# The products of a row of weights taken in turn over the two PSUM banks of a tile

## The chip, the cores and the metric

The kernel runs on one core of one Trainium2 chip. The metric is device time in microseconds of one execution. The kernel before takes 2224.1 us (median of three runs, 2220.75 to 2228.17). All times in the trace are counted from the start of the span.

## The reference

The function runs two residual networks of width 1024, one after the other, on 512 tokens; the first has 256 context tokens beside them. The first has one latent-attention layer and one gated-linear-attention layer, each modulated by a condition. The second has two layers, and each ends in the feed-forward block to which most of the change belongs:

```python
def conv_ffn(x, w_up, w_conv, b_conv, w_down):
    h = causal_dwconv(x @ w_up, w_conv, b_conv)     # 1024 -> 2 x 2816, three taps over the tokens
    gate, val = jnp.split(h, 2, axis=-1)
    return (jax.nn.silu(gate) * val) @ w_down

def shortconv_mixer(p, w_conv, b_conv):             # p = y @ od_w_in, 1024 -> 3 x 1024
    bg, cg, hx = jnp.split(p, 3, axis=-1)
    return bg * causal_dwconv(cg * hx, w_conv, b_conv)
```

The halves `gate` and `val` of the first, and `cg` and `hx` of the second, meet element by element, so the kernel computes matching 128 columns of both in one tile.

## The kernel before

**Products.** Activations lie with the features in the partitions and the tokens in the free dimension. For precision each float32 matrix product is made of three fp32r products: with weights and activations split into a rounded high part and a remainder, high x high, high x low and low x high are added in PSUM. `product` (L473) issues the three; `linear` (L480) does so for each row of 128 input features k, and, if the tile has two ranges of columns (`BOTH`: 0 to 512 and 512 to 768), first the three products of one range and then the three of the other. PSUM is used as four tiles of two banks, and columns 0 to 511 and 512 to 1023 of a tile lie in different banks.

**Tiles of two parts.** An up tile (`("up", l, f, j)`, L779: layer l, half f, 11 tiles j each, 44 in all) has 16 weight tiles of 128 x 128: eight for part 0 (`gate`) and eight for part 1 (`val`). `linear` is called once per part: 24 products into the first bank, then 24 into the second. A ch tile (`("ch", m)`, eight of them) does the same for `cg` and `hx`; after each follows a bg tile with eight weight tiles. After tile 0 of the first half of a layer, and after ch 0, the products of a norm run (`norm`, L493). Each half of a feed-forward block ends with eight dn tiles of 11 weight tiles.

**Weights.** `Plan` (L107 on) lists all weight tiles in the order in which the output tiles use them and cuts the list into packs of eight. An up tile begins on the first of a pack, so it has two whole packs. SyncE loads packs into five buffers `raw`. ScalarE rounds a pack to `whi` (L839), and GpSimd subtracts to get `wlo` (L1230); both have three buffers (`CONV = 3`, L26), used in turn. ScalarE may overwrite a buffer when the last output tile that uses the pack in it is done. It converts at two places of its own order (`convert`, L821): before it waits for an output tile, and, for up, ch, dn and od tiles (`EAGER`, L28), right after that wait. The two conditions that hold it back are

```python
if s >= CONV and plan.last[("split", s - CONV)] > n:          # L827
    break
...
    ac.wait_ge(sem("psum"), plan.last[("split", s - CONV)] + 1)   # L838
```

where `n` is the output tile reached and the semaphore `psum` counts finished output tiles. TensorE waits for a pack when it first takes a weight tile of it (`weights`, L464, the wait at L469). It also waits, per row k, until the low part of the activations is there (semaphore `lo`), and before a tile until the earlier user of its PSUM slot is read out (`tile`, L450).

**Around it.** VectorE scales a finished up tile by the norm, ScalarE and VectorE make the convolution, the SiLU and the product, and split the result again for the dn tiles. `Ahi`, `Alo`, `Bhi`, `Blo` are the split inputs of the up and ch tiles; for ch 0 their last rows are made while the tile runs.

Of the kernel before, what the change touches and what calls it, by code (L numbers as in the profile page):

```python
# [8 lines left out]
D, T, TC = 1024, 512, 256  # L9
N = T + TC  # L10
P = 128
KD = D // P
# [46 lines left out]
SAT, HAT, _at, _hat = {}, {}, 0, 0  # L59
# [262 lines left out]
def build(nc, a):  # L322
    fp32, fp22 = mybir.dt.float32, mybir.dt.float32r
    ALU, ACT, AX = mybir.AluOpType, mybir.ActivationFunctionType, mybir.AxisListType
    plan = PLAN
# [3 lines left out]
    def sem(name):  # L329
        if name not in sems:  # L330
            sems[name] = ctx.enter_context(nc.semaphore("s_" + name))
        return sems[name]
# [13 lines left out]
    with ctx:  # L346
        PS = [ctx.enter_context(nc.psum_tensor(f"ps{i}", [P, 1024], fp32)) for i in range(BANKS2)]
# [18 lines left out]
        V, Ohi = place(8704, "V", [TN, D]), place(14848, "Ohi", [KD, N], fp22)  # L366
        Olo = place(2560, "Olo", [KD, N], fp22)
# [13 lines left out]
        Ahi, Alo = place(20992, "Ahi", [KD, N], fp22), place(27136, "Alo", [KD, N], fp22)  # L381
# [26 lines left out]
        Bhi, Blo = place(14336, "Bhi", [KD, T], fp22), place(18432, "Blo", [KD, T], fp22)  # L408
# [38 lines left out]
        def _(pe):  # L447
# [11 lines left out]
            def done(last):  # L459
                last.then_inc(sem("psum"), 1)  # L460
# [3 lines left out]
            def weights(key, i, n=P):  # L464

                w = plan.first[plan.index[key]] + i
                s, j = w // UT, w % UT
                if s > seen[0]:
                    pe.wait_ge(sem("wlo"), s + 1)  # L469
                    seen[0] = s  # L470
                return (x[:, s % CONV, j * P:j * P + n] for x in (whi, wlo))

            def product(out, stat, mov, first, last):  # L473

                (sh, sl), (mh, ml) = stat, mov
                nc.tensor.matmul(out, sh, mh, start=first, stop=False)  # L476
                nc.tensor.matmul(out, sh, ml, start=False, stop=False)  # L477
                return nc.tensor.matmul(out, sl, mh, start=False, stop=last)  # L478

            def linear(key, hi, lo, k_at, ready, cols, offset=0, ks=None, col0=0):  # L480

                ps = PS[plan.slot[plan.index[key]]]
                ks = ks or list(range(plan.count[plan.index[key]]))
                for i, k in enumerate(ks):
                    if ready is not None:
                        pe.wait_ge(sem("lo"), ready + i)
                    w = tuple(weights(key, offset + i))
                    for c0, c1 in cols:
                        last = product(ps[:, col0 + c0:col0 + c1], w, (hi[:, k_at + k, c0:c1], lo[:, k_at + k, c0:c1]),
                                       i == 0, i == len(ks) - 1)  # L490
                return last

            def norm(name):  # L493
# [29 lines left out]
            BOTH, XO = [(0, T), (T, N)], [(0, T)]  # L523
# [37 lines left out]
            for t in range(TN):  # L561
                ps = tile(("v", t))
                for half in range(2):
                    for k in range(2):
                        w = tuple(weights(("v", t), 8 * k + 4 * half, 512))
                        tok = tuple(x[:, 3 + k, t * P:(t + 1) * P] for x in (Chi, Clo))
                        last = product(ps[:, 512 * half:512 * half + 512], tok, w, k == 0, k == 1)
# [34 lines left out]
            for u in range(NU):  # L602
                p, q, i = u // (2 * TN), u // 2 % TN, u % 2
# [4 lines left out]
                ps = tile(("PT", u))  # L608
# [14 lines left out]
            for m in range(8):  # L623
                ps = tile(("l0", m))
                for k in range(KD):
                    pe.wait_ge(sem("ol"), k + 1)
                    w = tuple(weights(("l0", m), k))
                    for c0, c1 in BOTH:
                        last = product(ps[:, c0:c1], w, (Ohi[:, k, c0:c1], Olo[:, k, c0:c1]), k == 0, k == KD - 1)
                done(last)  # L630

            for i in range(20, 23):
# [23 lines left out]
            for h in range(GH):  # L656
                tile(("gk", h))
                done(linear(("gk", h), Ahi, Alo, 0, None, BOTH))
                for l in range(8):
                    for t in here(GV_AT, l):  # L660
                        ps = tile(("gv", h, t))
# [76 lines left out]
            for w in range(3):  # L738
                for j in SX_AT[w]:
                    s5_in(j)  # L740
                ps = tile(("mv", w))
# [37 lines left out]
            def ffn(l):  # L779
                for f in range(2):  # L780
                    for j in range(FH):
                        tile(("up", l, f, j))
                        for part in range(2):
                            last = linear(("up", l, f, j), *((Ahi, Alo) if l else (Bhi, Blo)), 0, SAT[f"ffn{l}"] + 1, XO, offset=KD * part,
                                          ks=list(range(KD)), col0=T * part)
                        done(last)
                        if f == j == 0:
                            norm(f"ffn{l}")
                    for m in range(8):
                        tile(("dn", l, f, m))  # L790
                        done(linear(("dn", l, f, m), Fhi, Flo, 0, SAT[f"act{l}{f}"] + 1, XO))

            ffn(0)
            for m in range(8):
                tile(("ch", m))
                for part in range(2):
                    last = linear(("ch", m), Ahi, Alo, 0, SAT["mix1"] + 1, XO, offset=KD * part,
                                  ks=list(range(KD)), col0=T * part)
                done(last)
                if m == 0:  # L800
                    norm("mix1")
                tile(("bg", m))
                done(linear(("bg", m), Ahi, Alo, 0, None, XO))
# [1104 lines left out]
```

## Time and profile before

| | us |
|---|---|
| median of three runs | 2224.1 |
| the profiled execution | 2220.24 |
| its span, first to last instruction | 2218.5 |
| TensorE busy (matmuls) | 1969.7 |
| TensorE busy (weight loads, beside them) | 1590.9 |
| VectorE busy | 1167.7 |
| ScalarE busy | 890.8 |
| GpSimd busy | 695.8 |

The profile is of one execution. Busy times of the engines lie beside one another. Matmuls are pipelined: the time given for one runs past the start of the next, so the rate is read from the distance between starts, not from the length of one. The granted clock is the share of its full speed that TensorE's clock was given: 1.00 is 2.4 GHz, 0.50 is 1.2 GHz; its mean over the span is 0.948.

### The profile page before, as it was taken

How to read it: one execution, taken by the hardware profiler on the slowest of the kernel's cores; microseconds unless marked ns; L12 is line 12 of the kernel's file. 1: busy time of each engine (PE TensorE's matmuls, PEld its weight loads, DVE VectorE, ACT ScalarE, POOL GpSimd, SP SyncE). 2: the span in 40 equal slices, each digit the busy share in tenths (PEclk: the TensorE clock that was granted, in tenths of full speed). 3: DMA queues.
4: the chain of work that ended last, by engine and by line, in shares of the span. 5: the costliest groups of instructions: out<-in, count | busy, mean ns of one | idle time of the engine just before them, and what ended most of it. 6: DMA issues, size and time to landing. Idle time of an engine off the chain costs nothing.

```text
span 2218.5 us, 27597 instructions
## 1 busy us (share of the span) xinstructions
PE 1969.7 (89%) x10708; PEld 1590.9 (72%) x10708; DVE 1167.7 (53%) x1647; ACT 890.8 (40%) x1213; POOL 695.8 (31%) x310
## 2 busy tenths in 40 slices
PE   5999999998797887975782999999999999999996
PEld 4887777777585776854571788788778878878875
DVE  5124676662475956758799345225543563522542
ACT  4344566562344354452331444224432334423432
POOL 0221011112023224122236344344444443444432
PEclk9999999999897988988896999999999999999998
DMA  7221111121311011112120233233233232223321
GB/s 272 60 65 53 41 58 49 67 74 53 115 48 48 29 38 32 36 43 81 48 67 21 75 95 96 84 105 95 85 96 95 86 97 84 95 87 95 98 92 48
DMA packets 47122, 166.80 MB, mean 75 GB/s; under 512 B 5488, under 2 KB 5616, under 8 KB 46992
## 3 DMA queue, kind: packets, MB, share of 16 engines
q1 hardware_dynamic: 45360, 162.03, 22.8%
q10 hardware_dynamic: 1632, 3.01, 0.4%
q8 instruction: 86, 1.41, 0.3%
q14 instruction: 44, 0.36, 0.0%
HBM read 162.92 MB, written 2.10 MB: 74 GB/s over the span
## 4 chain that ended last, share of the span: by engine, by line
PE 73%; DVE 19%; ACT 4%; issue 2%; DMA 1%; POOL 0%; SPq 0%; ACTq 0%; DVEq 0%
PE ps L476 20%; PE ps L477 19%; PE ps L478 19%; PE ps L582 4%; PE ps L595 3%; DVE ex L1246 3%; PE ps L611 2%; DVE sq L1246 2%; DVE hf L1252 2%; DVE tmp L1246 1%; ACT ex L856 1%; DVE acc L1246 1%; PE ps L510 1%; DVE wS L1655 1%; ACT sq L856 1%
## 5 line engine op out<-in xcount | busy, mean ns | idle before, releaser
L1230 POOL TENSOR_TENSOR wlo<-raw,whi 128x1024 fp32r<-128x1024 f32 x251 | 608.3, 2437 | 1247.8 <-ACT whi L839 1247.7
L839 ACT ACTIVATE whi<-raw 128x1024 fp32r<-128x1024 f32 x251 | 257.6, 1056 | 627.3 <-PE ps L478 623.5
L476 PE MATMUL ps<-Ahi,whi 128*128 128x512 f32 (+1 forms) x784 | 314.7, 401 | 26.8 <-DVE mod L1246 9.5
L477 PE MATMUL ps<-Alo,whi 128*128 128x512 f32 (+1 forms) x784 | 310.2, 396 | 0.0
L478 PE MATMUL ps<-Ahi,wlo 128*128 128x512 f32 (+1 forms) x784 | 307.6, 392 | 0.0
L1246 DVE TENSOR_TENSOR ps<-ps,rstd 128x1024 f32<-128x1024 f32 (+1 forms) x60 | 69.7, 1161 | 257.0 <-PE ps L478 223.2
L476 PEld LDWEIGHTS ps<-Ahi,whi 128*128 128x128 f32 x784 | 151.9, 194 | 69.2 <-issue 16.0
L476 PE MATMUL ps<-Fhi,whi 128*128 128x512 f32 x416 | 166.4, 400 | 13.9 <-DVE Flo L1246 13.9
L478 PEld LDWEIGHTS ps<-Ahi,wlo 128*128 128x128 f32 x784 | 151.4, 193 | 32.6
L477 PEld LDWEIGHTS ps<-Alo,whi 128*128 128x128 f32 x784 | 152.1, 194 | 30.2 <-issue 0.5
L1252 DVE SCALAR_TENSOR_TENSOR cv<-ps,vec,cv 128x511 f32<-128x511 f32 (+1 forms) x176 | 131.9, 749 | 71.2 <-ACT cv L856 66.6
L477 PE MATMUL ps<-Flo,whi 128*128 128x512 f32 x416 | 164.6, 396 | 0.0
L478 PE MATMUL ps<-Fhi,wlo 128*128 128x512 f32 x416 | 162.9, 392 | 0.0
L1246 DVE TENSOR_TENSOR X<-ps,X 128x512 f32<-128x512 f32 x48 | 33.2, 693 | 207.7 <-PE ps L478 207.7
L477 PE MATMUL ps<-Blo,whi 128*128 128x512 f32 x352 | 138.6, 394 | 0.0
L476 PE MATMUL ps<-Bhi,whi 128*128 128x512 f32 x352 | 138.4, 393 | 0.0
L478 PE MATMUL ps<-Bhi,wlo 128*128 128x512 f32 x352 | 136.7, 388 | 0.0
L582 PE MATMUL ps<-K,Q 128*128 128x256 f32 (+1 forms) x320 | 114.5, 472 | 2.7 <-ACT sq L856 1.5
L476 PEld LDWEIGHTS ps<-Fhi,whi 128*128 128x128 f32 x416 | 78.5, 189 | 39.0 <-DVE Flo L1246 21.6
L856 ACT ACTIVATE sq<-sq,small 128x768 f32<-128x768 f32 (+1 forms) x96 | 76.2, 794 | 69.6 <-DVE small L1393 69.3
L478 PEld LDWEIGHTS ps<-Fhi,wlo 128*128 128x128 f32 x416 | 78.7, 189 | 17.9
L477 PEld LDWEIGHTS ps<-Flo,whi 128*128 128x128 f32 x416 | 78.9, 190 | 15.2
(258 smaller groups left out, 3909.3 us busy)
## 6 DMA issues: line engine op xcount, KB each, us to landing
raw<-in_units SPq DMA_DIRECT2D x299, 512.0 KB, 3.7
X<-in_xT SPq DMA_DIRECT2D x4, 512.0 KB, 9.4
out_xT<-X SPq DMA_DIRECT2D x8, 256.0 KB, 2.1
CX<-in_ctxT SPq DMA_DIRECT2D x4, 256.0 KB, 10.0
masks<-in_masks ACTq DMA_DIRECT2D x1, 512.0 KB, 6.8
acc<-in_rope ACTq DMA_DIRECT2D x1, 384.0 KB, 3.0
gmw<-in_gmw ACTq DMA_DIRECT2D x1, 384.0 KB, 2.9
bs<-in_bs ACTq DMA_DIRECT2D x1, 384.0 KB, 3.6
```

What stands on the lines that cost most here:

```text
L476: nc.tensor.matmul(out, sh, mh, start=first, stop=False)
L477: nc.tensor.matmul(out, sh, ml, start=False, stop=False)
L478: return nc.tensor.matmul(out, sl, mh, start=False, stop=last)
L510: last = nc.tensor.matmul(ps[g:g + 32, m * P:(m + 1) * P], cnd[:, k, :], raw[:, c % RAW, k * P:(k + 1) * P], start=k < 4, stop=k >= 4)
L582: last = nc.tensor.matmul(ps[:, o0:o0 + c1 - c0], Q[:, p % 2, i, q * P:(q + 1) * P], K[:, p % 2, i, c0:c1], start=True, stop=True)
L595: last = nc.tensor.matmul(ps[64 * i:64 * i + 64, 0:P], V[:, t, h * HV:(h + 1) * HV], PT[:, i, n * P:(n + 1) * P], start=n == 0, stop=n == ...
L611: last = nc.tensor.transpose(ps[:, n * P:(n + 1) * P], Pr[:, u % 3, n * P:(n + 1) * P], ident[:, :])
L839: nc.scalar.activation(whi[:, s % CONV, :], raw[:, c % RAW, :], ACT.Copy).then_inc(sem("whi"), 1)
L856: do(nc.scalar.activation(out, in_, f, scale=scale, **kw), sem_name)
L1230: nc.gpsimd.tensor_tensor(wlo[:, s % CONV, :], raw[:, plan.unit_at[("split", s)] % RAW, :], whi[:, s % CONV, :].bitcast(fp32), ALU.subtrac ...
L1246: do(TTi(out, x, y, op), s)
L1252: do(STTi(out, x, sc, y, op0, op1), s)
```

## The change

`in_turn` takes a list of parts, each with its piece of PSUM, its weights and its activations. It issues the high x high products of all parts, then the high x low ones, then the low x high ones. `linear` and the loop of the l0 tiles use it for the column ranges of a row; with one range its order is the order of `product`. `two_parts` replaces the two calls of `linear` for up and ch tiles: for each row k it takes one weight tile of each part and issues the six products in turn over the two banks. The plan, the packs, the buffers and the other engines' programs are untouched.

```diff
+            def in_turn(parts, first, last):
+
+                for out, (sh, _), (mh, _) in parts:
+                    nc.tensor.matmul(out, sh, mh, start=first, stop=False)
+                for out, (sh, _), (_, ml) in parts:
+                    nc.tensor.matmul(out, sh, ml, start=False, stop=False)
+                for out, (_, sl), (mh, _) in parts:
+                    end = nc.tensor.matmul(out, sl, mh, start=False, stop=last)
+                return end
+
             def linear(key, hi, lo, k_at, ready, cols, offset=0, ks=None, col0=0):
...
                     w = tuple(weights(key, offset + i))
-                    for c0, c1 in cols:
-                        last = product(ps[:, col0 + c0:col0 + c1], w, (hi[:, k_at + k, c0:c1], lo[:, k_at + k, c0:c1]),
-                                       i == 0, i == len(ks) - 1)
+                    last = in_turn([(ps[:, col0 + c0:col0 + c1], w, (hi[:, k_at + k, c0:c1], lo[:, k_at + k, c0:c1]))
+                                    for c0, c1 in cols], i == 0, i == len(ks) - 1)
+                return last
+
+            def two_parts(key, hi, lo, ready):
+
+                ps = PS[plan.slot[plan.index[key]]]
+                for k in range(KD):
+                    pe.wait_ge(sem("lo"), ready + k)
+                    w = [tuple(weights(key, KD * part + k)) for part in (0, 1)]
+                    last = in_turn([(ps[:, T * part:T * part + T], w[part], (hi[:, k, 0:T], lo[:, k, 0:T]))
+                                    for part in (0, 1)], k == 0, k == KD - 1)
                 return last
...
                         tile(("up", l, f, j))
-                        for part in range(2):
-                            last = linear(("up", l, f, j), *((Ahi, Alo) if l else (Bhi, Blo)), 0, SAT[f"ffn{l}"] + 1, XO, offset=KD * part,
-                                          ks=list(range(KD)), col0=T * part)
-                        done(last)
+                        done(two_parts(("up", l, f, j), *((Ahi, Alo) if l else (Bhi, Blo)), SAT[f"ffn{l}"] + 1))
...
                 tile(("ch", m))
-                for part in range(2):
-                    last = linear(("ch", m), Ahi, Alo, 0, SAT["mix1"] + 1, XO, offset=KD * part,
-                                  ks=list(range(KD)), col0=T * part)
-                done(last)
+                done(two_parts(("ch", m), Ahi, Alo, SAT["mix1"] + 1))
```

## Rows read from the trace of the kernel before

**Rows 1.** The page's busy times, shares of the span and numbers of instructions.
```profile
PE 1969.7 (89%) x10708; PEld 1590.9 (72%) x10708; DVE 1167.7 (53%) x1647; ACT 890.8 (40%) x1213; POOL 695.8 (31%) x310
```
**Rows 2.** The page's chain that ended last, shares of the span by engine.
```profile
PE 73%; DVE 19%; ACT 4%; issue 2%; DMA 1%; POOL 0%; SPq 0%; ACTq 0%; DVEq 0%
```
**Rows 3.** One stretch of up tiles: length, busy us per engine, clock, DMA share, GB/s.
```profile
1455.00:1564.00 109.00, 109.00 (x478) 89.44 (x477) 47.99 (x60) 42.12 (x53) 47.83 (x20) 1.00 0.32 97
```
**Rows 4.** Timeline of TensorE, one up tile: start, length, instruction [idle before <- releaser].
```profile
1323.86 0.39 PE L476 MATMUL ps<-Bhi,whi 128*128 128x512 f32 x1
...
1329.13 0.39 PE L478 MATMUL ps<-Bhi,wlo 128*128 128x512 f32 x1
1329.36 0.39 PE L476 MATMUL ps<-Bhi,whi 128*128 128x512 f32 x1
```
**Rows 5.** Timeline of TensorE after a long wait for weights, in a mu tile.
```profile
1136.67 0.76 PE L476 MATMUL ps<-Ahi,whi 128*128 128x512 f32 x1 [5.61 <-POOL wlo L1230]
1137.23 0.63 PE L477 MATMUL ps<-Alo,whi 128*128 128x512 f32 x1
1137.66 0.63 PE L478 MATMUL ps<-Ahi,wlo 128*128 128x512 f32 x1
...
1140.99 0.40 PE L477 MATMUL ps<-Alo,whi 128*128 128x512 f32 x1
```
**Rows 6.** Timeline of TensorE, one row of weights with two column ranges.
```profile
129.74 0.40 PE L476 MATMUL ps<-Hhi,whi 128*128 128x512 f32 x1
...
130.44 0.28 PE L476 MATMUL ps<-Hhi,whi 128*128 128x256 f32 x1
...
130.79 0.40 PE L476 MATMUL ps<-Hhi,whi 128*128 128x512 f32 x1
```
**Rows 7.** Timelines of ScalarE and GpSimd after the same up tile began.
```profile
1324.14 2.01 ACT L839 ACTIVATE whi<-raw 128x1024 fp32r<-128x1024 f32 x2 [6.17 <-PE ps L478]
1325.28 4.80 POOL L1230 TENSOR_TENSOR wlo<-raw,whi 128x1024 fp32r<-128x1024 f32 x2 [6.20 <-ACT whi L839]
```
**Rows 8.** Timelines of GpSimd and TensorE, the first weights of the kernel.
```profile
49.05 2.42 POOL L1230 TENSOR_TENSOR wlo<-raw,whi 128x1024 fp32r<-128x1024 f32 x1 [48.54 <-ACT whi L839]
51.62 0.77 PE L476 MATMUL ps<-Hhi,whi 128*128 128x512 f32 x1 [3.50 <-POOL wlo L1230]
...
55.53 0.40 PE L476 MATMUL ps<-Hhi,whi 128*128 128x512 f32 x1
```
**Rows 9.** Timeline of TensorE after two shorter waits.
```profile
62.83 0.80 PE L476 MATMUL ps<-Hhi,whi 128*128 128x512 f32 x1 [2.99 <-DVE Hlo L1252]
...
65.74 0.39 PE L478 MATMUL ps<-Hhi,wlo 128*128 128x512 f32 x1
...
999.18 0.47 PE L476 MATMUL ps<-ghi,whi 128*128 128x512 f32 x1 [1.85 <-POOL wlo L1230]
999.49 0.40 PE L477 MATMUL ps<-glo,whi 128*128 128x512 f32 x1
```
**Rows 10.** One stretch of the gated-attention stage; columns as in rows 3.
```profile
861.40:867.70 6.30, 5.23 (x20) 4.67 (x21) 4.60 (x6) 3.13 (x8) 3.23 (x3) 0.50 0.00 0
```
**Rows 11.** Timelines of TensorE and GpSimd where the first norm follows an up tile.
```profile
1280.13 0.39 PE L477 MATMUL ps<-Blo,whi 128*128 128x512 f32 x1
1280.45 4.78 POOL L1230 TENSOR_TENSOR wlo<-raw,whi 128x1024 fp32r<-128x1024 f32 x2 [5.82 <-ACT whi L839]
```
**Rows 12.** Timelines of TensorE and GpSimd in tile ch 0.
```profile
1639.47 0.39 PE L476 MATMUL ps<-Ahi,whi 128*128 128x512 f32 x1
1640.89 5.20 POOL L1230 TENSOR_TENSOR wlo<-raw,whi 128x1024 fp32r<-128x1024 f32 x2 [5.15 <-ACT whi L839]
...
1647.48 0.50 PE L476 MATMUL ps<-Ahi,whi 128*128 128x512 f32 x1 [2.60 <-DVE Alo L1252]
```
**Rows 13.** Timelines of GpSimd and TensorE before tile ch 3.
```profile
1689.03 4.78 POOL L1230 TENSOR_TENSOR wlo<-raw,whi 128x1024 fp32r<-128x1024 f32 x2 [8.09 <-ACT whi L839]
1693.11 0.39 PE L476 MATMUL ps<-Ahi,whi 128*128 128x512 f32 x1
```

More of the change, by code:

```diff
@@ L627, in _ @@
                     w = tuple(weights(("l0", m), k))
-                    for c0, c1 in BOTH:
-                        last = product(ps[:, c0:c1], w, (Ohi[:, k, c0:c1], Olo[:, k, c0:c1]), k == 0, k == KD - 1)
+                    last = in_turn([(ps[:, c0:c1], w, (Ohi[:, k, c0:c1], Olo[:, k, c0:c1])) for c0, c1 in BOTH],
+                                   k == 0, k == KD - 1)
                 done(last)
```

## The prediction

> **What bounds the kernel now.** I read the page's busy times first, then its chain of waits, then the stages by stretches, then single instructions around one tile. TensorE is busy 1969.7 of 2218.5 us [rows 1], and it holds 73% of the chain that ended last [rows 2]: the end is set by the stream of products, so a microsecond taken from or added to that stream moves the end by a microsecond. In the up stages nothing else shows: in 109 us of up tiles TensorE is busy for all 109.00 us at full clock, in 478 products, 0.228 us each, while VectorE, ScalarE and GpSimd have work for 48, 42 and 48 us [rows 3]. There is no idle time to win back there. The change can act on the spacing of the products, or on what they wait for.
>
> **The order over the two banks.** Every product loads its weights anew, 10708 loads for 10708 matmuls [rows 1], so the number of instructions stays. What could shrink is the time from one product to the next. Inside a part all products add into one bank. The tile shown starts at 1323.86; at 1329.36 begins its 25th product, the first of part 1 and the first into the other bank, and it follows its predecessor by 0.23 us [rows 4], the mean of the stage. Changing bank is neither quicker nor slower than staying, so I price the alternation at 0. The other end is the spacing of the columns alone: at half clock two such products start 0.43 us apart [rows 5], half of which is 0.215, so at most 0.228 - 0.215 = 0.013 us for each of 52 x 48 = 2,496 products (44 up tiles, 8 ch tiles), 32 us. The Trainium skill (TensorE: Matmul & The Clock Gate, Back-to-back issue gap) spaces isolated products of 512 columns by N/2.4 + 2.5 ns, 216 ns; an alternation that reached it would take, as an estimate, 30 us off the sum below.
>
> The tiles with columns 0 to 512 and 512 to 768 (c, gate0, kr, Q, K, l0, r, gk: 51 tiles with 280 rows of weights) keep their weights and their waits; only six products change places. Today a row takes 0.70 + 0.35 = 1.05 us [rows 6] with one change of bank in the middle and one at its end. I take 0. The bound is again the columns alone, 0.97 us (three times 0.215 and three times half of it), 0.08 x 280 = 23 us; a loss is not to be seen, since the 256-column products, each with its weight load, already follow one another in 0.35 / 3 = 0.12 us. Tiles with one column range issue the same products in the same order as before: 0.
>
> **The wait that is added.** This is where I put the time. An up tile has 16 weight tiles, in two packs of eight; part 0 uses the first pack and part 1 the second. Now part 0 runs alone for 24 products, about 5.5 us, before anything needs the second pack. After the change the first row already takes one weight tile of each pack, so the wait for the second pack's `wlo` stands before the tile's first product, and all 48 products queue behind it. The converted packs have three buffers. The second pack of tile n goes where the first pack of tile n-1 was, and ScalarE frees that on the semaphore of tile n-1's last product. The plan is not touched, so this stays. The trace shows it: tile n-1 gives way to n at 1323.86, ScalarE's two conversions start at 1324.14, released by the products, and GpSimd's two `wlo` run from 1325.28, 4.80 us together [rows 7]. The first of the two is tile n's second pack: ready at 1325.28 + 2.40 = 1327.68. From the end of a `wlo` to the product that waited for it takes 0.15 us (49.05 + 2.42 = 51.47, product at 51.62) [rows 8]. So the first product moves from 1323.86 to 1327.83: **3.97 us of idle TensorE per tile**, in place of a wait that 5.5 us of part 0 covered.
>
> Nothing shortens it: ScalarE converts that pack first, the moment the tile ends, and GpSimd is free. And nothing else becomes late: the other engines' 48 us in ten tiles only get more room.
>
> **The clock.** TensorE then stands still for nearly 4 us in every tile. After the idle stretches of that size in this trace it comes back at half clock. After 3.50 us the next 12 products take from 51.62 to 55.53, 3.91 us against 2 x 1.05 = 2.10 [rows 6, 8]: 1.81 lost. After 5.61 us of waiting for `wlo`, ten products take 4.32 us against 2.28: 2.04 lost, with 0.43 us steps in it [rows 5]. After 2.99 us it is eight products in 2.91 us against 1.52, 1.39 lost; after 1.85 us the clock holds, and the first step is 0.31 instead of 0.23, 0.08 lost [rows 9]. I take 2.04: that row is the same wait (a product of whole 512-column rows on GpSimd's `wlo`), followed by an undisturbed stream as here. The ends are 0.08 (clock never falls) and 3.15, half of the 6.3 us at half clock in a stretch where TensorE idles for another 6.30 - 5.23 = 1.07 us [rows 10]. The Trainium skill (TensorE: Matmul & The Clock Gate, HAM oscillation — how this bites in real kernels) describes a kernel that waits for data between bursts and comes back throttled in every one, with some 1.67 us throttled each time, so about 0.84 lost. The rows agree that the clock falls, not on the price; by the page's price the sum below would be, as an estimate, 52 us lower.
>
> **The sum**, on the profiled execution's 2220.24 us (0.17% under the median of 2224.1):
> - Up tiles that pay in full: in the first half of each layer the tiles 2 to 10, in the second half all 11 (tile 0 there follows a dn tile that holds the needed buffer to its end): 2 x 20 = 40 tiles x (3.97 + 2.04) = 240.4.
> - Tile 1 of each layer's first half: the norm's products stand between, and the first product takes effect only at 1280.13 - 0.23 = 1279.90. `wlo` is done at 1280.45 + 2.39 = 1282.84, product at 1282.99: 3.09 + 2.04 = 5.13, twice: 10.3 [rows 11]. Tile 0 there: 0, as its second pack waits for a tile that ended a whole ev or od tile earlier.
> - ch 0: `wlo` at 1640.89 + 2.60 = 1643.49, product at 1643.64 instead of 1639.47: 4.17 + 2.04. But today ch 0 also waits 2.60 us for the last piece of `Alo` [rows 12] and restarts for 0.08. With six products per row of weights instead of three that piece is reached after twice the time, when it is there: -2.68. Net 3.5.
> - ch 1 to 7: a bg tile lies between, so both packs are converted beside it, but the second is done at 1689.03 + 4.78 = 1693.81, product at 1693.96 instead of 1693.11 [rows 13]: 0.85 + 0.08, seven times: 6.5. Today part 0 hides it.
>
> Together 260.7 us: 2220.24 + 260.7 = **2481 us**, 12% slower. With 1.39 per fall of the clock it is 2453.
>
> **The rivals.**
> - *The clock holds.* 0.08 in place of 2.04, 43 times: 84 us less, 2397. For it: up tiles are dense streams, and after 1.85 us the clock held. Against it: every longer idle stretch in [rows 5, 8, 9] brought half clock. Chance 0.08.
> - *The clock stays down longer*, 3.15 each: 48 us more, 2529. For it: [rows 10]. Against it: that stretch has another wait in it, and the up tile has 11 us of unbroken products. Chance 0.06.
> - *Alternating banks does speed the products*, by the bound of 32 + 23 = 55 us, and the wait is paid as well: 2426. For it: 0.228 is above 0.215. Against it: the bank step in [rows 4]. Chance 0.07.
> - *Faster*: the alternation gives those 55 us, and the second pack is in time: 2165. It decides at the point where an up tile's wait is under 48 x 0.013 = 0.6 us; that needs `wlo` 3.3 us sooner, and the conversion cannot start before the previous tile ends. Chance 0.02.
> - *The change does nothing*: neither wait nor gain, 2220. It would take a free buffer that the plan doesn't have. Chance 0.01.
>
> **How the numbers follow.** The forecast, with falls of the clock between 1.39 and a little over 2.04 us (2453 to 2490), has 0.76. To hold 8 in 10 the range goes down to the fast-alternation case and a little over its own top: 2412 to 2500. A difference of 0.3%, 7 us, is about what a measurement of this kernel tells from none; only the last two rivals lie within it or beyond it on the fast side, so faster 0.02, same 0.01, slower 0.97.
>
> **What would show it.** In the trace after: TensorE idle before the first product of each up tile, nearly 4 us each, released by GpSimd's `wlo`, some 43 times; up tiles 17 us apart in place of 11; half clock at the start of each; VectorE, ScalarE and GpSimd busy for the same total. The steps inside a tile should still be 0.228 us on the mean at full clock; 0.215 would show the alternation. The prediction is wrong if `wlo` of the second pack starts before the previous tile ends, or if the products come back at full clock. The least certain term is the fall of the clock: 88 of the 261 us.

## The result and the profile after

The changed kernel takes 2470.07 us (median of four runs, 2464.36 to 2476.96), the kernel before in the same comparison 2222.43 us (2217.19 to 2228.17). The ratio is 1.1115, with a 95% interval of 1.1074 to 1.1156: 11% slower. The forecast was 2481 us with a range of 2412 to 2500. The profiled execution took 2464.36 us with a span of 2462.5 us, 244.0 us longer than the span of before. One of the six executions of the last kernel below took 3954.79 us, where the others took 2201 to 2210; it is counted in that kernel's median and left out of its ratio.

First the page: busy times with shares of the span and numbers of instructions, the granted clock in 40 slices, and the shares of the chain that ended last.

```profile
PE 2055.1 (83%) x10708; PEld 1641.6 (67%) x10708; DVE 1167.7 (47%) x1647; ACT 890.4 (36%) x1213; POOL 692.0 (28%) x310
...
PEclk9999999998979988979698989889999989998898
...
PE 69%; DVE 17%; ACT 6%; issue 4%; POOL 3%; DMA 1%; SPq 0%; ACTq 0%; DVEq 0%
```

Beside [rows 1] nothing was added: the same instructions on every engine, and the same busy time on VectorE, ScalarE and (within 4 us) GpSimd. TensorE is busy for 85.4 us more with the same 10708 products, so some of them run slower, and its share of the span still falls from 89% to 83%, so it also stands still. GpSimd, 0% of the chain in [rows 2], now holds 3% of it.

Next TensorE's waits, grouped by the line that waited and the releaser (us in total, times, longest).

```profile
PE ps L483 <- DVE cv L1265: 104.9, 28, 3.8
PE ps L483 <- POOL wlo L1243: 70.4, 25, 5.6
```

And one stretch of ten up tiles; columns as in [rows 3].

```profile
1518.80:1685.70 166.90, 129.42 (x481) 101.70 (x481) 49.81 (x62) 44.07 (x56) 46.95 (x21) 0.88 0.21 63
```

In [rows 3] 478 products took 109.00 us at full clock; here 481 take 166.90 us, 37.5 us of it idle, and the clock has a mean of 0.88. The other engines do the same work as there, spread over half as much time again. One restart shows both losses (TensorE, ScalarE, GpSimd and VectorE, timelines; "x2" is two instructions in one line).

```profile
1298.82 0.63 PE L487 MATMUL ps<-Bhi,wlo 128*128 128x512 f32 x2
1303.19 1.19 PE L483 MATMUL ps<-Bhi,whi 128*128 128x512 f32 x2 [3.75 <-POOL wlo L1243]
1304.18 1.05 PE L485 MATMUL ps<-Blo,whi 128*128 128x512 f32 x2
1305.03 1.05 PE L487 MATMUL ps<-Bhi,wlo 128*128 128x512 f32 x2
...
1307.59 0.99 PE L487 MATMUL ps<-Bhi,wlo 128*128 128x512 f32 x2
1308.41 0.62 PE L483 MATMUL ps<-Bhi,whi 128*128 128x512 f32 x2
1308.88 0.40 PE L485 MATMUL ps<-Blo,whi 128*128 128x512 f32 x1
...
1299.56 2.00 ACT L852 ACTIVATE whi<-raw 128x1024 fp32r<-128x1024 f32 x2 [8.86 <-PE ps L487]
...
1300.69 4.68 POOL L1243 TENSOR_TENSOR wlo<-raw,whi 128x1024 fp32r<-128x1024 f32 x2 [11.90 <-ACT whi L852]
...
1302.33 3.10 DVE L1265 SCALAR_TENSOR_TENSOR cv<-ps,vec,cv 128x511 f32<-128x511 f32 x4 [1.55 <-ACT cv L869]
```

The last product of a tile starts at 1298.82 + 0.23 = 1299.05. ScalarE converts from 1299.56, GpSimd makes two `wlo` from 1300.69, the first done at about 1300.69 + 2.34 = 1303.03, and the next tile's first product starts at 1303.19. That is the order of [rows 7], with the product now behind it. Then pairs start 0.85 us apart, half clock, until they are back at 0.47. This restart is at half clock from its first product on. In the most frequent kind the first products run at full clock and the fall comes some products later:

```profile
1320.58 0.71 PE L483 MATMUL ps<-Bhi,whi 128*128 128x512 f32 x2 [3.75 <-DVE cv L1265]
1321.12 0.62 PE L485 MATMUL ps<-Blo,whi 128*128 128x512 f32 x2
1321.58 0.67 PE L487 MATMUL ps<-Bhi,wlo 128*128 128x512 f32 x2
1322.05 1.05 PE L483 MATMUL ps<-Bhi,whi 128*128 128x512 f32 x2
1322.90 1.05 PE L485 MATMUL ps<-Blo,whi 128*128 128x512 f32 x2
```

The releaser needs care. Of the up tiles' waits the profile puts 28 down to `cv` of VectorE, and the rest to GpSimd's `wlo`. VectorE's row begins at 1302.33 and holds four instructions of 0.78 us, the first of which ends at 1303.1, within 0.1 us of `wlo`. From these rows alone either could be the one that released the product; the experiments decide it.

Where the 244.0 us lie, by distances between starts of products:

| | us |
|---|---|
| idle ahead of 42 up tiles, mean 3.88 (a normal step taken off) | 162.9 |
| lost inside these 42 tiles against 48 products at 0.229 us, mean 1.66 | 69.9 |
| ch 2 to 7: 0.84 of idle time and some 0.09 behind it, each | 5.6 |
| ch 0, net of the waits for `Alo` that are gone | 2.3 |
| first up tile of the second layer: waits for `Alo` that are gone | -1.3 |
| rows with two column ranges, 280 x 0.007 | 2.0 |

Together 241.4 us. The other 2.6 us are the balance of small differences elsewhere, each within some 2 us. Ch 1 does not wait: the products of the norm stand between it and ch 0, `wlo` is done at 1779.47 + 4.78 = 1784.25, and its first product starts at 1784.42 right behind the one before it (TensorE's line of ch 1, then GpSimd's, then TensorE's line of ch 2).

```profile
1784.42 0.67 PE L483 MATMUL ps<-Ahi,whi 128*128 128x512 f32 x2
1779.47 4.78 POOL L1243 TENSOR_TENSOR wlo<-raw,whi 128x1024 fp32r<-128x1024 f32 x2 [11.45 <-ACT whi L852]
1801.80 0.71 PE L483 MATMUL ps<-Ahi,whi 128*128 128x512 f32 x2 [0.67 <-POOL wlo L1243]
```

### The profile page after: what moved, and what is told of

It reads as the page before. It is cut to its first block, busy times and chain, and to the rows that moved or that the text cites. A ratio compares the mean times of both kernels' runs of the same rounds, so it can differ in the third digit from the quotient of the medians.

```text
span 2462.5 us, 27597 instructions
## 1 busy us (share of the span) xinstructions
PE 2055.1 (83%) x10708; PEld 1641.6 (67%) x10708; DVE 1167.7 (47%) x1647; ACT 890.4 (36%) x1213; POOL 692.0 (28%) x310
## 4 chain that ended last, share of the span: by engine, by line
PE 69%; DVE 17%; ACT 6%; issue 4%; POOL 3%; DMA 1%; SPq 0%; ACTq 0%; DVEq 0%
PE ps L483 18%; PE ps L487 17%; PE ps L485 17%; PE ps L601 4%; POOL wlo L1243 3%; PE ps L614 2%; DVE ex L1259 2%; PE ps L630 2%; ACT whi L852 2%; DVE sq L1259 1%; DVE cv L1265 1%; DVE hf L1265 1%; DVE tmp L1259 1%; PE ps L476 1%; PE ps L478 1%
## 5 line engine op out<-in xcount | busy, mean ns | idle before, releaser
L483 PE MATMUL ps<-Ahi,whi 128*128 128x512 f32 (+1 forms) x784 | 283.4, 422 | 108.9 <-DVE cv L1265 52.4
L485 PE MATMUL ps<-Alo,whi 128*128 128x512 f32 (+1 forms) x784 | 275.2, 411 | 0.0
L487 PE MATMUL ps<-Ahi,wlo 128*128 128x512 f32 (+1 forms) x784 | 274.5, 410 | 0.0
L483 PE MATMUL ps<-Bhi,whi 128*128 128x512 f32 x352 | 124.8, 439 | 77.8 <-DVE cv L1265 52.4
L485 PEld LDWEIGHTS ps<-Alo,whi 128*128 128x128 f32 x784 | 157.4, 205 | 35.1 <-issue 0.2
L483 PEld LDWEIGHTS ps<-Bhi,whi 128*128 128x128 f32 x352 | 73.4, 214 | 102.4 <-DVE cv L1265 58.0
L487 PE MATMUL ps<-Bhi,wlo 128*128 128x512 f32 x352 | 121.0, 428 | 0.0
L485 PE MATMUL ps<-Blo,whi 128*128 128x512 f32 x352 | 120.8, 427 | 0.0
```

Of the source, the lines that this page charges most:

```text
L487: end = nc.tensor.matmul(out, sl, mh, start=False, stop=last)
```

## Experiments

Two theories stood at the start. One: the time is the wait for the second pack and the fall of the clock behind it, and the order over the banks is worth nothing. The rival: the alternation itself changes the speed of the products, for better or worse, and hides in the sum.

**The wait without the alternation.** The kernel before, with each up and ch tile made to take one weight tile of each pack before its first product.

```diff
                         tile(("up", l, f, j))
+                        tuple(weights(("up", l, f, j), 0))
+                        tuple(weights(("up", l, f, j), KD))
...
                 tile(("ch", m))
+                tuple(weights(("ch", m), 0))
+                tuple(weights(("ch", m), KD))
```

> The kernel before, with one thing added: at the start of each up and ch tile TensorE takes a weight tile of both packs, so it waits for the second pack's wlo before the first product; the order of all products and the banks is that of before. If the added wait is the cause, this is as slow as the changed kernel: 2470 us, 2455 to 2485, with 3.9 us of idle before 43 tiles and half clock after most. If the order over the banks is the cause, 2222 us. If both share it, in between.

Measured: 2479.27 us, ratio 1.1151 (1.1119 to 1.1183). The waits of TensorE:

```profile
PE ps L476 <- DVE cv L1256: 108.1, 28, 3.9
PE ps L476 <- POOL wlo L1234: 75.9, 27, 5.6
```

Ten up tiles and a half, columns as in [rows 3], and then one restart in TensorE's timeline:

```profile
1515.50:1690.00 174.50, 135.92 (x494) 106.73 (x493) 53.38 (x66) 45.22 (x57) 46.94 (x20) 0.85 0.21 64
```
```profile
1295.36 0.59 PE L476 MATMUL ps<-Bhi,whi 128*128 128x512 f32 x1 [3.85 <-POOL wlo L1234]
```

The products are in the old order, and the whole slowdown is there, with the same two lines of waits. The ratios of this kernel and of the changed one, 1.1151 and 1.1115, have intervals that overlap. In the two profiled executions the span is 11 us longer here: the idle stretch is 0.11 us longer (4.02 against 3.91 between starts, some 5 us over 42 tiles; perhaps because the two waits here stand one behind the other, which was not tested), and the time lost inside the 42 tiles sums to 81 us instead of 69.9, while the stages ahead of the up tiles are 6.5 us shorter, 2 of them the rows with two column ranges.

**The alternation without the wait.** The changed kernel, with the weight tiles of both parts listed row by row in the plan, so that the first pack serves rows 0 to 3 of both parts and the second rows 4 to 7. Nothing else changes; the second pack is again needed only halfway through the tile.

```diff
+        def both_parts(name, m0, m1):
+            return [(name, k, m) for k in range(KD) for m in (m0, m1)]
...
-                         ktiles(f"up{l}", f * FH + j) + ktiles(f"up{l}", 2 * FH + f * FH + j))
+                         both_parts(f"up{l}", f * FH + j, 2 * FH + f * FH + j))
...
-            tile(("ch", m), [("ch", m + 1)], ktiles("oin", 8 + m) + ktiles("oin", 16 + m))
+            tile(("ch", m), [("ch", m + 1)], both_parts("oin", 8 + m, 16 + m))
...
-                    w = [tuple(weights(key, KD * part + k)) for part in (0, 1)]
+                    w = [tuple(weights(key, 2 * k + part)) for part in (0, 1)]
```

> The changed kernel, with the weight tiles of both parts listed in the order of use (row 0 of part 0, row 0 of part 1, row 1 ...), so that the first pack holds rows 0 to 3 of both parts and the second pack is needed after 24 products, as before. Banks are still taken in turn. If the wait on the second pack is the cause: 2222 + 2 for the rows of two column ranges (0.007 us x 280) - 3 for ch 0, about 2221 us, with steps of 0.229 us. If TensorE waits for VectorE's reads of PSUM (the profile of after names the cv instructions as releaser for 105 us), nothing changes: 2470. If alternating banks speeds the products and only the wait hid it: 2190 or less, with steps under 0.22 us.

Measured: 2222.77 us, ratio 0.9982 (0.9963 to 1.0002). What is left of the waits for `wlo` at the line with the first product of a row, and two stretches of up tiles:

```profile
PE ps L486 <- POOL wlo L1246: 11.7, 4, 5.6
```
```profile
1470.00:1570.00 100.00, 100.00 (x431) 80.98 (x430) 47.77 (x59) 40.59 (x51) 43.05 (x18) 1.00 0.33 95
2020.00:2120.00 100.00, 100.00 (x439) 82.05 (x438) 42.92 (x54) 37.92 (x48) 43.06 (x18) 1.00 0.31 95
```

The slowdown is gone, the line of waits on `cv` with it, and TensorE is busy throughout. In the second stretch a product takes 100 / 439 = 0.228 us, as in [rows 3]: 0.228 in turn over two banks, 0.228 in one bank. (The first stretch has 0.232; more on that at the end.) The waits named "cv" were waits for the pack: `cv` is computed as before here, and nothing waits.

**The same plan with the old order.** The plan of the last experiment, the products of a row bank by bank everywhere, in the tiles with two column ranges too.

```diff
-                    last = in_turn([(ps[:, T * part:T * part + T], w[part], (hi[:, k, 0:T], lo[:, k, 0:T]))
-                                    for part in (0, 1)], k == 0, k == KD - 1)
+                    for part in (0, 1):
+                        last = product(ps[:, T * part:T * part + T], w[part], (hi[:, k, 0:T], lo[:, k, 0:T]),
+                                       k == 0, k == KD - 1)
```

> As the run with mixed packs, but in every row the three products of one bank first and then the three of the other (the order of before, in up, ch and the tiles of two column ranges). Against the run with mixed packs this is the order over banks alone. If the order is worth nothing: the same time within 0.3%, steps of 0.229 us in up tiles, and 1.053 us for a row of two column ranges against 1.060. If alternation gains: slower than the mixed run by up to 33 us.

Measured: 2221.48 us, ratio 0.9989 (0.9974 to 1.0003). The two orders lie within each other's intervals. So the alternation gives nothing that can be measured in the up tiles; with intervals of some 4 us either way, the totals could hide 0.002 us for each of its 2,496 products. In the rows with two column ranges, where the trace is finer than the total, it costs a little: 1.053 us a row in the old order, here and before, and 1.060 in turn, as in the kernel after the change (TensorE's timeline, one row of weights and the start of the next):

```profile
129.96 0.51 PE L483 MATMUL ps<-Hhi,whi 128*128 128x512 f32 x2
130.31 0.52 PE L485 MATMUL ps<-Hlo,whi 128*128 128x512 f32 x2
130.66 0.52 PE L487 MATMUL ps<-Hhi,wlo 128*128 128x512 f32 x2
131.02 0.51 PE L483 MATMUL ps<-Hhi,whi 128*128 128x512 f32 x2
```

**The clock by itself.** To split the loss into idle time and slow clock, TensorE is kept at work in the wait: 16 extra products (13 where the norm's stand between) ahead of a tile, written to the piece of PSUM that the tile's first product overwrites. Nothing is left out.

```diff
+                late = key[1] == 0 if key[0] == "ch" else (key[2], key[3]) != (0, 0)
+                if late:
+                    pe.wait_ge(sem("lo"), ready)
+                    sh, _ = weights(key, 0)
+                    for _ in range(16 if key[0] == "ch" or key[2:] != (0, 1) else 16 - 3):
+                        nc.tensor.matmul(ps[:, 0:T], sh, hi[:, 0, 0:T], start=True, stop=True)
```

> The changed kernel, but in the tiles that wait TensorE spends the wait on 16 products (13 after a norm) with the first pack's first weight tile, whose result the tile's first product overwrites: 3.66 us of work in 3.9 us of waiting. The wait itself stays. If the excess inside the tiles (1.66 us on the mean of 42) is the fall of the clock: 2470 - 43 x 1.6 = 2401 us and full clock in the up stages. If the excess comes from the restart or the new order instead: 2470 us.

Measured: 2399.96 us, ratio 1.0796 (1.0766 to 1.0826). Waits, and a stretch of up tiles:

```profile
PE ps L483 <- POOL wlo L1249: 19.4, 35, 5.6
```
```profile
1518.00:1660.00 142.00, 140.41 (x604) 112.40 (x603) 50.38 (x62) 44.66 (x57) 46.13 (x20) 1.00 0.22 67
```

The clock stays at 1.00, the time lost inside the tiles falls from 69.9 to 3.3 us, and the kernel is 70 us faster than the changed one although it does some 680 products more. The delay is there as before, only filled. So the fall of the clock costs 70 us, what the table above has for it, and the delay of the second packs and the small terms the other 178 of the 248 us.

**Part 1 three rows behind part 0.** The second pack is needed 9 products later, about 2.1 us, so about 1.9 us of wait stay: does the clock hold?

```diff
+                for step in range(KD + 3):
+                    rows = [(part, step - 3 * part) for part in (0, 1) if 0 <= step - 3 * part < KD]
...
+                    got = [(part, k, tuple(weights(key, KD * part + k))) for part, k in rows]
+                    for (a, b) in [(0, 0), (0, 1), (1, 0)]:
+                        for part, k, s in got:
+                            last = nc.tensor.matmul(ps[:, T * part:T * part + T], s[a], (hi, lo)[b][:, k, 0:T],
+                                                    start=k == 0 and a == b == 0, stop=k == KD - 1 and a == 1)
```

> The changed kernel with part 1 three rows behind part 0: nine products of part 0 stand before the second pack is needed, and from there the two banks are taken in turn. If the wait is a fixed point in time (the second pack's wlo, 3.88 us after the products of the last tile give way), the idle time per tile falls by the nine products, 3.88 - 9 x 0.229 = 1.82 us: 2222 + 43 x 1.9 = 2304 us if the clock holds, 2375 if it falls as before. If each tile pays a fixed price for taking two packs at once, 2470.

Measured: 2301.52 us, ratio 1.0348 (1.0317 to 1.038). The waits of part 1, and a stretch of up tiles:

```profile
PE ps L512 <- POOL wlo L1247: 71.6, 43, 1.7
```
```profile
1480.00:1600.00 120.00, 104.64 (x449) 83.30 (x448) 47.75 (x59) 40.54 (x51) 42.60 (x18) 1.00 0.28 83
```

43 waits of up to 1.7 us (1.87 between starts, a normal step taken off), and the clock is at 1.00: a tile takes 12.95 us, 11 and the wait, with 0.08 us lost at each restart, the value of [rows 9]. The waits now all carry the name of `wlo`, though a `cv` ends within 0.1 us of it here too: ahead of the product at 1502.56 `wlo` is done at 1502.42 and the first `cv` at 1502.46.

**Part 1 six rows behind.** The same edit with 6 for 3: the second pack is needed after 18 products, 4.1 us.

> As before with part 1 six rows behind: 18 products, 4.12 us, are more than the 3.88 us of the wait. If the wait is a fixed point in time, nothing is left of it: 2222 us, and full clock in the up stages. If what counts is that both packs are in use for most of the tile, most of the 248 us stay.

Measured: 2224.54 us, ratio 1.0 (0.998 to 1.002). A stretch of up tiles:

```profile
1460.00:1570.00 110.00, 110.00 (x482) 90.06 (x481) 48.45 (x61) 42.60 (x54) 47.88 (x20) 1.00 0.32 96
```

No idle time: 4.1 us of part 0 cover the 3.9 us of the conversion. With the lag at 0, 3 and 6 rows the kernel goes from 2470 over 2302 to 2225 us.

**A fourth converted buffer.** The change as it is, with four buffers for converted packs and, in the same memory, three for loaded ones.

```diff
-RAW, CONV = 5, 3
+RAW, CONV = 3, 4
```

> The changed kernel with four buffers for converted packs, and three instead of five for loaded ones to make room. If the wait is for the buffer that the last tile still uses, the second pack is converted one tile earlier and the up tiles have no idle time: 2222 us, if three load buffers cost nothing elsewhere, up to 2260 if they do. If the wait comes from the length of the conversion itself or from PSUM, 2470.

Measured: 2263.05 us, ratio 1.0176 (1.0145 to 1.0206). The wait for loads (DMA), and a stretch of up tiles:

```profile
PE ps L529 <- DMA raw<-in_units: 26.6, 13, 3.6
```
```profile
1320.00:1430.00 110.00, 110.00 (x481) 89.90 (x480) 53.36 (x66) 49.28 (x61) 47.85 (x20) 1.00 0.33 96
```

The second pack of an up tile now has a buffer before the previous tile ends, and the wait is gone without any change to the order: it was the buffer, held to the previous tile's last product. The 40 us that remain, a little more than expected, come earlier: the first up tile starts at 1309.9 instead of 1268.1, and from there to the end this kernel takes as long as before (949.8 against 950.4 us). TensorE waits for the loads in one line 26.6 us, where the same line of before has 10.4:

```profile
PE ps L510 <- DMA raw<-in_units: 10.4, 5, 3.8
```

So they are most likely the price of two load buffers fewer; three load buffers with three converted ones, which would show it, were not run.

**A version faster than both.** With the mixed plan in hand, the waits that remain in the up and dn stages are those for the last rows of `Flo`, the split result that the dn tiles read. The first dn tile meets them; a second dn tile has rows ready meanwhile. So the rows of the first two dn tiles (and of the first two od tiles) are interleaved, on top of the plan with the old order.

```diff
+DN_TURN = ([(0, k) for k in range(8)] + [(1, k) for k in range(5)] + [(0, k) for k in range(8, FH)]
+           + [(1, k) for k in range(5, FH)])
+OD_TURN = [(0, k) for k in range(5)] + [(1, k) for k in range(5)] + [(0, k) for k in range(5, 8)] + [(1, k) for k in range(5, 8)]
...
+            def turned(key, turn, ready):
+
+                ps = [tile((*key, m)) for m in (0, 1)]
+                rows = 1 + max(k for _, k in turn)
+                for i, (m, k) in enumerate(turn):
+                    pe.wait_ge(sem("lo"), ready + k)
+                    last = product(ps[m][:, 0:T], tuple(weights((*key, 0), i)), (Fhi[:, k, 0:T], Flo[:, k, 0:T]),
+                                   k == 0, k == rows - 1)
+                    if k == rows - 1:
+                        done(last)
```

> A version meant to beat both. Base: mixed packs with the old order of the products. In ch 0, rows taken for two parts reach the last row of activations later, and a wait of 2.6 us is gone. The same is done where dn 0 and od 0 wait for their last rows: dn 0 takes rows 0 to 7, then dn 1 rows 0 to 4, then dn 0 rows 8 to 10, then the rest of dn 1; od 0 and od 1 likewise with five rows each. Tile dn 0 and od 0 take 4 and 5 us longer than their neighbours today. If the late rows are all there is to that: 2221 - 4 x 4 - 5 = 2200 us, 1% under the kernel before. If VectorE or ScalarE then hold the later tiles, the gain is smaller or nil, 2215 to 2222.

Measured: 2210.83 us, ratio 0.994 (0.9921 to 0.9958): faster, by less than expected. TensorE's timeline shows the two places.

```profile
1399.20 0.51 PE L498 MATMUL ps<-Fhi,whi 128*128 128x512 f32 x1 [1.89 <-DVE Flo L1296]
...
1774.80 0.47 PE L498 MATMUL ps<-Fhi,whi 128*128 128x512 f32 x1 [3.41 <-issue]
```

A row that I had taken for early is late too (1.89 us here, four such waits in all), and TensorE stands for 3.41 us ahead of the first od tile; I read this as the second od tile's slot in PSUM, which is claimed ahead of the first one's products. The next version changes both: the turn of the dn tiles begins with seven rows of the first tile and six of the second, that of the od tiles with six and six, and the second tile is opened only at its first product.

```diff
-DN_TURN = ([(0, k) for k in range(8)] + [(1, k) for k in range(5)] + [(0, k) for k in range(8, FH)]
-           + [(1, k) for k in range(5, FH)])
+DN_TURN = ([(0, k) for k in range(7)] + [(1, k) for k in range(6)] + [(0, k) for k in range(7, FH)]
+           + [(1, k) for k in range(6, FH)])
...
-                ps = [tile((*key, m)) for m in (0, 1)]
+                ps = [tile((*key, 0)), None]
...
+                    ps[m] = ps[m] if ps[m] is not None else tile((*key, m))
```

> The version of the last run with its order mended by its trace. There TensorE still stood for 1.9 to 2.0 us in each of the four dn stages, since the low parts of rows 7 to 10 all come after the last up tile, so row 7 is late too; and 3.4 us before od 1, whose PSUM tile was taken too early. Now dn 0 takes rows 0 to 6, dn 1 rows 0 to 5, then the rest; od 0 and od 1 rows 0 to 5 each, and the second tile is opened when it is first used. If these waits are on the path: 11 us and a fall or two of the clock less than the 2211 us of the last run, 2198. If something else sets the end there, 2211 stays.

Measured: 2204.6 us, ratio 0.9914 (0.9887 to 0.994), 0.9% faster than the kernel before, though not the 2198 that was expected. The waits for `Flo`, before and here, and the page's busy times:

```profile
PE ps L476 <- DVE Flo L1246: 13.9, 12, 2.8
PE ps L498 <- DVE Flo L1297: 2.8, 1, 2.8
```
```profile
PE 1966.4 (89%) x10708; PEld 1597.0 (73%) x10708; DVE 1166.8 (53%) x1647; ACT 890.5 (40%) x1213; POOL 695.5 (32%) x310
```

Before, TensorE waited 13.9 us for `Flo`, 12 times; now once. From the last product ahead of a half's dn tiles to the first behind them, three of the four halves take 60.67 us, against 64.6 to 65.5 in the mixed plan with the old order: 264 products in 265 steps of 0.229, without a stop. The gain of this step lies there. The od tiles got 1 us slower by it, 48.81 against 47.84 us in the last version: the 3.41 us ahead of them are gone, but the one wait for `Flo` that is left stands here, and behind it the products come back at half clock, 0.43 us apart.

```profile
1775.09 0.80 PE L498 MATMUL ps<-Fhi,whi 128*128 128x512 f32 x1 [2.78 <-DVE Flo L1297]
1775.68 0.63 PE L499 MATMUL ps<-Flo,whi 128*128 128x512 f32 x1
1776.11 0.63 PE L500 MATMUL ps<-Fhi,wlo 128*128 128x512 f32 x1
```

## Why the prediction was right, and where it was off

**What bounds the kernel**: held. TensorE's stream set the end, and what was taken from it came out one to one: 3.88 + 1.66 us for 42 tiles and the small terms make 241.4 of the span's 244.0 us.

**The order over the banks, priced at 0**: held. The second and third experiments differ only in it, 2222.77 against 2221.48 us, a difference within the noise. The Trainium skill (TensorE: Matmul & The Clock Gate, Back-to-back issue gap) has 216 ns for isolated products of 512 columns; neither order reached it in an up tile, the steps stayed at 0.228 to 0.233 us.

**The rows with two column ranges, priced at 0**: off by 2 us. A row became 7 ns longer, and there are 280. "A loss is not to be seen" was wrong, by an amount that the total can't show.

**The wait of 3.97 us per up tile**: held, the mechanism as told and the size within 0.1: 3.91 in the 40 tiles that pay in full. The first experiment brings the wait back without the alternation, the fourth buffer and the mixed plan each take it away with the alternation left in. Tile 1 of the first halves: 3.24 us against 3.09. Ch 2 to 7: 0.84 against 0.85. Ch 1 was counted with them and has no wait: [rows 13] show the place before ch 3, and only ahead of ch 1 do the products of the norm give GpSimd more time. The first up tile of the second layer was put at 0 for its weights, but its waits for `Alo` were left out: it took 12.25 us before and takes 10.99 now, as they are gone like those of ch 0.

**The clock, 2.04 us per restart**: this is the term that was mis-sized. That the clock falls after most of the waits was right, but the loss has a mean of 1.66 us, inside the 1.39 to 2.04 of the forecast's range, and it is no constant. Of 42 restarts 22 lost 1.65 to 1.69 us, four 1.8, ten 2.4 to 2.6, and six about 0.08, where the clock stayed up. One such restart in TensorE's timeline after the change, with an idle stretch of the same 3.75 us as above:

```profile
1354.62 0.71 PE L483 MATMUL ps<-Bhi,whi 128*128 128x512 f32 x2 [3.75 <-DVE cv L1265]
1355.16 0.63 PE L485 MATMUL ps<-Blo,whi 128*128 128x512 f32 x2
1355.62 0.62 PE L487 MATMUL ps<-Bhi,wlo 128*128 128x512 f32 x2
1356.08 0.62 PE L483 MATMUL ps<-Bhi,whi 128*128 128x512 f32 x2
```

Pairs are 0.46 us apart from the second on. The prediction took one row, [rows 5], for all tiles, and that row lay within the spread, not at its middle. It is a restart at half clock from the first product on, 0.56 us to the second; ten of the 42 were like that, and they are the ten that lost 2.4 to 2.6. In five more the fall came between the first product and the second, and in 21 a few products later. Of the three rows priced, 1.81, 2.04 and 1.39, the mean is 1.75 and would have come closer. 42 x 2.04 is 86 us, where the table has 69.9 and the filled wait 70. The first experiment, with the same stops, has a mean of 1.93, as the clock held in one tile of 42 there instead of six, and 16 lost 2.3 us or more instead of ten. The Trainium skill (TensorE: Matmul & The Clock Gate, HAM oscillation — how this bites in real kernels) describes such a burst as throttled for some 1.67 us, so about 0.84 us lost; here it was twice that on the mean, so its price was further off than the row's.

**The sum**: 260.7 us forecast; the terms measured make 241.4. Of the 19.3 us too many, 15.8 are the clock (85.7 against 69.9), 2.1 the idle time of the up tiles (165.0 against 162.9), 2.1 the ch tiles (10.0 against 7.9) and 1.3 the first up tile of the second layer, less the 2.0 of the two-column rows that were not foreseen.

**The rivals**: the clock that holds (2397) is what the filled wait brought about, 2399.96, but not what this kernel's clock did, except in six tiles. The clock that stays down longer and the faster products fell with the spread above and with the third experiment. The free buffer that the plan didn't have is the fourth converted one: with it the wait was gone, and no faster products came in its place.

**What would show it**: the waits, the distance of up tiles (16.6 us mostly, 17 was said) and the busy totals came as told. Half clock at the start of each tile did not: in 27 of the 42 the first products came back at full clock, which the prediction had named as a sign that it was wrong; in 21 of these the clock fell within the tile, so that the cost was there all the same. The name of the releaser did not come either: for over half of the waits the profile wrote `cv`, not `wlo`.

## What to carry to other kernels

Reordering work over two halves of a tile also reorders what it first needs: before taking products in turn, look at which buffer the second half's weights wait for, and what hides that wait today. If the interleaving is wanted, interleave the weights in the packs as well, or let the second half lag by as many rows as the conversion takes; both brought all of the 248 us back here. And a wait on the engine that bounds the kernel is to be priced with the restart behind it, as a spread over several rows and not by one.

## What the runs showed of the hardware

- After idle stretches of 3.2 to 3.9 us the clock fell to half in 36 of 42 up tiles and stayed up in six. What decides it stays open. In 21 of the 36 the first products ran at full clock and the fall came only then: in the tile that starts at 1286.60 the starts lie 310, 231, 226, 233, 236 and 376 ns apart, and then 427. After 1.87 us of idle (part 1 three rows behind) the clock held in all 40 up tiles that had it. The length of the idle stretch alone does not settle it: in the first version with interleaved dn tiles the clock held after 3.41 us (ahead of the product at 1774.80) and fell to 0.50 after 1.89 us (ahead of the one at 1949.63).
- The products run at one of two paces, 0.229 or 0.233 us (10.99 or 11.20 us a tile), for whole stages, at a granted clock of 1.00. Before, one of the four up stages had the slow one; in the mixed plan with alternation three, in the same plan with the old order one. The order of banks does not decide it. What does stays open.
- The releaser in the profile is a guess where two candidates end together: in the restart shown `cv` and `wlo` ended within 0.1 us of each other, and 28 waits got the wrong name. Experiments that moved one of the two told them apart.
